# A decoder block on eight cores: x loaded in four parts, and eight up pairs ahead of the first down pair

## What was changed

`XPARTS` goes from 2 to 4: x is loaded, squared and scaled in four parts of two feature tiles (2064 bytes per partition) in place of two parts of four. `DOWN_LAG` goes from 7 to 8: up pairs 0 to 7 stand ahead of down pair 0, then two up pairs follow each down pair. The order before ends up 19, up 20, down 7, up 21, down 8, down 9, down 10; after, it ends up 20, up 21, down 7, down 8, down 9, down 10. The host lays the chunks out in that order too.

```diff
-XPARTS = 2
+XPARTS = 4
 XK = KD // XPARTS
...
-DOWN_LAG = 7
+DOWN_LAG = 8
 
 def ffn_order():
 
     order = [("up", p) for p in range(DOWN_LAG)]
     up = DOWN_LAG
     for j in range(NF // 2):
         order.append(("down", j))
         for _ in range(min(2, NF - up)):
             order.append(("up", up))
             up += 1
     return order
...
             sp.dma_start(brow[0:NBUCKET + 1, :], bucket_rows).then_inc(s_rb, 16)
-            sp.dma_start(xt[:, XK:KD, :], x[:, XK:KD, :]).then_inc(s_x[1], 16)
+            for i in range(1, XPARTS):
+                ks = slice(i * XK, (i + 1) * XK)
+                sp.dma_start(xt[:, ks, :], x[:, ks, :]).then_inc(s_x[i], 16)
...
-            square_x(0)
-            square_x(1)
+            for i in range(XPARTS):
+                square_x(i)
```

## What the kernel has to compute

```python
h = rmsnorm(x, g_mix)
pu, pv, q, k, v, gate_a, gate_b = split(h @ w_in)
y_a = spatial_gating(gelu(pu), gelu(pv), g_sgu, w_s, b_s)
y_b = swa_sink_attention(q, k, v, sinks, rel_bias)      # window 128, 8 heads, 2 KV heads
x = x + (sigmoid(gate_a) * (y_a @ w_pa) + sigmoid(gate_b) * (y_b @ w_pb)) @ w_out
h2 = rmsnorm(x, g_ffn)
gate, val = split(causal_depthwise_conv(h2 @ w_up, w_conv, b_conv))   # width 3, D_FF = 2816
x = x + (silu(gate) * val) @ w_down
return rmsnorm(x, g_final)
```

## The kernel as it stood

| what | value |
|---|---|
| median of 3 runs | 258.57 us (258.09 to 259.0) |
| profiled execution, its own time | 258.15 us |
| its span, slowest core (6) | 256.4 us (cores 254.7 to 256.4) |
| busy share TensorE / VectorE / ScalarE | 95% / 43% / 32% |
| TensorE's wait for the first weights | 4.8 us, ends at 14.0 us |
| mean granted clock, core 6 | 0.878 |
| DMA | 62.96 MB, mean 246 GB/s |
| chain that ended last | TensorE 90%, DMA 4%, VectorE 2% |

### Profiler output for the unedited kernel

The page is one execution under the profiler, slowest core; times in us unless marked ns, Lnnn a source line. Parts: engine busy times, 40 slices in busy tenths (PEclk is TensorE's granted clock), DMA queues, the critical chain, the costliest instruction groups (busy, mean ns, idle before and its releaser), DMA issues.

```text
span 256.4 us, 4222 instructions; the slowest of 8 cores (254.7 to 256.4 us)
## 1 busy us (share of the span) xinstructions
PE 244.6 (95%) x1708; PEld 230.1 (90%) x1708; DVE 109.5 (43%) x285; ACT 80.9 (32%) x178; POOL 4.4 (2%) x14
## 2 busy tenths in 40 slices
PE   8489999999999999999999999999999999999991
PEld 8268987999897999999999999999999999999970
DVE  1472440248910113313416482643618163772853
ACT  3401400623523000001007344250606324560642
POOL 1001000100000000000010000000000000000000
PEclk9869989988999988988889888888988888889997
DMA  6999999999777486879785867887878788760002
GB/s 165 301 337 325 339 233 223 394 346 340 239 235 249 173 248 252 282 266 285 268 284 178 271 234 271 309 273 284 273 245 303 270 266 279 276 224 0 0 1 82
DMA packets 10569, 62.96 MB, mean 246 GB/s; under 512 B 1152, under 2 KB 2741, under 8 KB 3382
## 3 DMA queue, kind: packets, MB, share of 16 engines
q1 hardware_dynamic: 10252, 62.43, 73.4%
q10 hardware_dynamic: 298, 0.27, 0.4%
HBM read 61.78 MB, written 0.92 MB: 245 GB/s over the span
## 4 chain that ended last, share of the span: by engine, by line
PE 90%; DMA 4%; DVE 2%; ACT 1%; issue 1%; SPq 1%; ACTq 0%; DVEq 0%
PE ps L894 70%; DMA raw<-in_weights 4%; PE aux L876 4%; PE aux L878 4%; PE aux L877 4%; PE ps L876 2%; PE ps L877 2%; PE ps L878 2%; PE aux L967 1%; PE aux L986 1%; PE aux L976 1%; PE ps L1000 1%; PE aux L1076 0%; DVE w_lo L601 0%; DVE conv L809 0%
## 5 line engine op out<-in xcount | busy, mean ns | idle before, releaser
L894 PE MATMUL ps<-h,raw 128*128 128x130 f32 (+1 forms) x544 | 72.1, 295 | 4.8 <-DMA raw<-in_weights 4.8
L894 PEld LDWEIGHTS ps<-h2r,raw 128*128 128x128 f32 x576 | 75.9, 216 | 0.7
L894 PE MATMUL ps<-h2r,raw 128*128 128x130 f32 x576 | 76.0, 301 | 0.0
L894 PEld LDWEIGHTS ps<-h,raw 128*128 128x128 f32 x544 | 68.4, 201 | 7.0 <-DMA raw<-in_weights 5.0
L450 ACT ACTIVATE w_hi<-raw 128x1024 fp32r<-128x1024 f32 x26 | 27.0, 1052 | 54.6 <-DMA raw<-in_weights 45.1
L601 DVE TENSOR_TENSOR w_lo<-raw,w_hi 128x1024 fp32r<-128x1024 f32 x26 | 31.5, 1218 | 0.0
L823 DVE TENSOR_TENSOR conv<-conv 128x128 f32<-128x128 f32 x22 | 6.4, 292 | 51.0 <-ACT conv L562 50.0
L809 DVE SCALAR_TENSOR_TENSOR conv<-ps,par,conv 128x128 f32<-128x128 f32 x72 | 20.1, 342 | 0.0
L876 PE MATMUL aux<-w_hi,f_lo 128*128 128x512 f32 x44 | 19.2, 437 | 0.4 <-DVE f_lo L827 0.4
L877 PE MATMUL aux<-w_lo,f_hi 128*128 128x512 f32 x44 | 18.3, 417 | 0.0
L878 PE MATMUL aux<-w_hi,f_hi 128*128 128x512 f32 x44 | 18.3, 417 | 0.0
(11 more groups left out here) (144 smaller groups left out, 191.0 us busy)
## 6 DMA issues: line engine op xcount, KB each, us to landing
raw<-in_weights SPq DMA_DIRECT2D x56, 1024.0 KB, 6.7
xt<-in_x SPq DMA_DIRECT2D x2, 516.0 KB, 6.0
band<-band_rows SPq DMA_DIRECT2D x4, 256.0 KB
gfin<-in_g_final SPq DMA_DIRECT2D x1, 512.0 KB, 8.7
band_rows<-rrow SPq DMA_DIRECT2D x1, 384.0 KB
out_dram<-outbuf SPq DMA_DIRECT2D x1, 352.0 KB, 2.8
wsT<-in_w_s SPq DMA_DIRECT2D x1, 256.0 KB, 21.4
out_dram<-outbuf ACTq DMA_DIRECT2D x1, 160.0 KB, 2.7
```

Of the source, the lines that this page charges most:

```text
L894: mm = pe.matmul(dst, w_tile(u, at0 + k), acts[:, k, cols], start=k == 0, stop=k == kn - 1)
```

## On the chip

The edit cost 11.8% of the run time.

The changed kernel takes 288.88 us (median of 6 runs, 287.22 to 290.2) against 258.74 us for the kernel before beside it: ratio 1.118, 95% interval 1.1147 to 1.1214. The forecast was slower, 272.5 us, range 266 to 278. The direction holds, the loss is 30 us in place of 14. Medians are of all runs, and ratios with an interval use only runs in which no die lagged the other at a lower granted clock.

The account below looks back on a forecast made before the run. The chain of up pair, down-chunk landing and taps was to bound the feed-forward cycles; 2.8 + 11 + 2.7 + 0.2 - 2 = 14.7 us, less some for shorter landings, gave 272.5 us, range 266 to 278.

Parts of the forecast that it names:

- the forecast's mechanism: Feed-forward part: down chunks fetched one up pair later delay ScalarE's in-order copy and the taps freeing a bank; slack 1.3 us.
- The number of waits and their first size: Feed-forward part: up pair 8 starts 2.8 us late (165.4 against 162.6), then five longer cycles, up pairs 10 to 18.
- the length of a cycle: Feed-forward loop: one up pair, one landing and the taps, 13.6 us against 11.4, +2.2 for each of five cycles, +11.
- the 6.0 read from the rows: Landing of a down chunk: from the end of up pair 7 near 162.6 to the start of ScalarE's copy at 168.67.
- the discount for an emptier queue: Feed-forward cycles: the emptier queue shortens landings, so 13.6 us was taken in place of the summed 13.9.
- The return of the clock after the last wait: After the last stall: idle time should raise the granted clock, -2 us.
- The tail: End of the kernel: three vector rounds of 2.8 us in place of one; last result 12.5 us after the last up pair, +2.7.
- The quarters of x: Start of the kernel: no gain, as first matmuls wait for weights whose issues move back by two more, +0.2 us.

## Looking back

### Why the prediction was right in direction and too small in size

**The main cause of the loss: each down chunk is fetched one up pair later, and ScalarE's in-order copy of it holds up the taps that TensorE's next PSUM slot needs.** That was the forecast's mechanism, and it holds. With only the order changed (eight up pairs ahead, x still in two parts) the kernel lost 34.6 us (276.39 against 241.78). With TensorE's new order and x in four parts but the chunks fetched in the old order, the loss was 3.9 us (245.67). With TensorE's order and x untouched and only the fetch order changed, the time rose by 25 us (276.3 against 251.2), and TensorE waited six times for taps, 19.8 us in all. The kernel before had about 1.3 us of slack in that chain, and the change starts the chain one up pair (3.9 us) later, while the up pair that waits for its end keeps its place.

**The number of waits and their first size.** Six waits were forecast, at up pairs 8 to 18; there are six. Up pair 8 was to start 2.8 us late; it starts 4.9 us late on the slowest core, of which 1.5 us had come up before, so 3.4.

**The step that failed: the length of a cycle, taken as one up pair (3.9 us), one landing and the taps, 13.6 us in all.** Its parts were the right ones, but the up pair was priced at full clock. The cycle took 15.7 us on the slowest core (167.60 to 246.31, five cycles): an up pair of 5.7 us in the mean (6.49, 6.49, 5.30, 3.86, 6.43), a landing of 5.9 (6.49, 5.54, 4.89, 6.12, 6.64), copy and taps 4.1. The landings were right at the 6.0 read from the rows, only the discount for an emptier queue was not there on this core. The up pair was taken at the duration that it has while TensorE is busy without a gap, but it is the first work behind a wait of 2.6 to 4.4 us. Behind waits of 3.83, 4.21 and 3.86 us the granted clock is 0.58, behind 3.26 us it is 0.72, and behind 2.64 us it stays at 1.00. Five cycles cost 21.4 us in place of 11, and 9 of the 10.4 us between them are those up pairs (5 x 1.8). The forecast gave the clock a price once, and with the wrong sign: it took 2 us off because idle time would raise it, which none of its rows shows.

That the lower clock comes from the waits is shown: with 20 matmuls of ones put into each of the six waits of the changed kernel, fetches and waits for landings left as they were, the up pairs behind them ran at a granted clock of 1.00, and two of them took 7.2 us together where one alone had taken 5.5 to 6.85 us. The time was 269.50 us, 6.9 us under the 276.39 of the kernel with eight up pairs and x in two parts on the same chip, although the fill overshot the taps by 0.8 us in one of the cycles. With 15 matmuls in each wait most cycles took 13.3 us, still set by the fill, and the one that a landing of 6.3 us set, its up pair at full clock, took 14.0: on either side of the forecast's 13.6. The Trainium skill's page "TensorE: Matmul & The Clock Gate", Part 1, states that the array's clock is gated to half of 2.4 GHz when TensorE has been idle and opens again with work; this trace agrees: in one stretch of the changed kernel a matmul of 128x130 is recorded with 272 to 584 ns, and the up pairs behind the waits take up to 6.5 us in place of 3.86.

The spread of the cores says the same. Core 3 of the changed kernel, whose span is 273.7 us, in the chain that ended last:

```profile
164.95 3.86 PE ps L896 x32
...
168.87 4.83 DMA raw<-in_weights
...
177.74 3.86 PE ps L896 x32
...
181.67 4.90 DMA raw<-in_weights
...
190.60 5.40 PE ps L896 x32
```

Three of its five up pairs behind a wait, from up pair 8 to 16, kept the full clock, its landings are 5.1 us in the mean, and its cycle is 13.7 us (164.95 to 233.40). Core 7 lost it in four of five and has 15.7. The metric is the slowest core, so the forecast's cycle fits the core that was luckiest with its clock and not the one that counts. Over all eight cores of that trace TensorE waits 48 times for taps. Behind 11 of these waits (2.54 to 3.53 us long) the next two up pairs took 7.4 us on the timeline, full clock; behind the other 37 (1.82 to 4.84 us) they took 8.8 to 10.4. The length of the wait alone doesn't tell which: on core 3 the clock held through a wait of 3.46 us and was lost behind one of 2.64. What does, no run here settles.

**The return of the clock after the last wait: forecast -2 us, measured +1.6.** From the start of up pair 18, the last one behind a wait, to the end of the last up pair the changed kernel takes 1.6 us longer than the kernel before; its first two up pairs there take 9.95 us at a clock of 0.73.

**The tail: forecast +2.7 us, measured +2.7, and 1.5 more behind it.** Behind the last up pair TensorE has 9.7 us of work before it needs the last `f_lo` (the low part of the last hidden values, which the last down units multiply), and VectorE's rounds (2.8 us each) deliver that 12.4 us after the last up pair. The three short waits there are followed by a stretch at a granted clock of 0.53 (279.2 to 282.5; 1.00 there in the kernel before), which the forecast did not have. With the fetch order put back, this tail is what remains: 3.9 us over the kernel before, 3.4 over the kernel with only x in four parts.

**The quarters of x: forecast +0.2 us, measured +0.5 (ratio 1.0015, 0.9987 to 1.0044), not told from nothing.** With x in four parts alone the first long wait of TensorE is still for weights, 4.0 us.

**The sum.** Forecast 2.8 + 11 + 2.7 + 0.2 - 2 = 14.7. On the slowest cores' spans: 1.5 before up pair 6 ends, 3.4 for the first wait, 21.4 for five cycles, 1.6, 2.7 and 1.5: 32.1 us. Of the 1.5 us before the feed-forward part 0.5 is the later first weights; where the rest comes from stays open.

### What to carry to other kernels

When the order of work sets the order of fetches as well, work out for each chunk which event frees its buffer and what waits for it: here one up pair more ahead of the first down pair moved each down chunk behind a later event, and an in-order engine passed the delay on to work that doesn't need the chunk. Before moving work, look at whether that engine already waits for landings (ScalarE for 45 us in the trace before): then each landing that comes later is passed on at once, and only the slack behind it, 1.3 us here, is left to take it up.

When a forecast has TensorE waiting for some microseconds again and again, cost the work right behind each wait at a lower clock (up to 6.5 us in place of 3.9 here), and take the slowest core, not the mean. And such a loop costs more where the kernel before runs faster: a cycle with the wait took 15.7 us in one session and 15.8 in another, while a cycle without the long waits took 11.5 us at a clock of 0.88 in the first and 10.4 at 0.98 in the second. The eighth up pair cost 30 us in the first (with x in four parts) and 35 us in the second.

### What the runs showed of the hardware

- Waits of TensorE of 3.3 to 4.2 us brought the granted clock of the next up pair to 0.58 (three times) and 0.72 on the slowest core; one of 2.64 us left it at 1.00. Over all eight cores two up pairs behind a wait took 7.4 us in 11 of 48 cases (waits of 2.54 to 3.53 us) and 8.8 to 10.4 us in 37 (1.82 to 4.84 us). In a kernel without the long waits, waits for taps of up to 1.5 us left the up pairs behind them at 3.85 us.
- Matmuls of ones (128x128, 0.22 us each at full clock) put into the waits kept the clock at 1.00 in the up pairs behind them. They are no free gain: too many of them set the cycle themselves.
- The same kernel took 241.78, 251.18 and 258.74 us in three sessions, on more than one chip; the mean granted clock of its slowest core was about 0.98, 0.92 and 0.88. Kernels with the six waits (eight up pairs alone, the later fetch alone, both changes) took 276.4, 276.3 and 288.9 us there.
- A chunk of 1 MB that TensorE's next step hung on landed 4.9 to 6.6 us after it was asked for on core 7 (5.9 in the mean) and 4.8 to 5.8 on core 3 (5.1), against the 6.0 read before: shorter on one core and not on the other.
